# GpSimd makes the low parts of the output-projection weights in a two-layer decoder trunk

## The chip, the cores and the metric

The kernel runs on one core of one Trainium2 chip. The metric is device time in microseconds, from launch to end: the median of three runs is 1441.37 us (1439.45 to 1443.11). The profile is one further execution, which took 1445.34 us.

## What is computed

Two decoder layers run over 320 tokens (a prompt of 256 and 8 samples of 8 tokens), with 1024 features, all in fp32. Cut to what matters here, one layer is

```python
hn = rmsnorm(x, norm1_g) * (1 + sc1) + sh1
xr, yr, ga, gb, gate_a, gate_b = split(hn @ w_in)
xc = causal_depthwise_conv(xr, 4 taps)                  # and its RG-LRU scan gives hseq
ya = (gelu(yr) * hseq) @ w_branch_a                     # branch A
u  = ga * sigmoid(gb)
v  = silu(layernorm(causal_depthwise_conv(u, 31 taps)))
yb = v @ w_branch_b + b_branch_b                        # branch B
m  = sigmoid(gate_a) * ya + sigmoid(gate_b) * yb
x  = x + (1 + g1) * (m @ w_out)                         # the output chunks
hn2 = rmsnorm(x, norm2_g) * (1 + sc2) + sh2
x  = x + (1 + g2) * mixer(hn2)   # layer 0: dense SwiGLU; layer 1: top 2 of 8 experts
```

## The kernel before

Activations lie as 8 tiles of 128 features by 320 tokens. The weights come as a stream of chunks, each 128 partitions by 1024 columns of fp32 (512 KB). Each chunk gives one output tile: 8 products over the 8 tiles of the input (k = 0 to 7). A layer's mixer has 72 chunks: 0 to 47 for `w_in`, 48 to 55 for branch A, 56 to 63 for branch B (`BB` is 56) and 64 to 71 for the output projection (`WO` is 64, `PER_LAYER` is 72). Layer 0's dense SwiGLU adds 66 more.

To keep fp32 accuracy at the faster matmul rate, a chunk is split in two: ScalarE copies it to `whi` (a rounded fp32r, line 942), and another engine takes `wlo` = `raw` - `whi`, the low part. The activations are split the same way, and TensorE multiplies three times for each k: high by high, low by high, high by low (lines 623 to 625), 24 matmuls for a chunk. A few chunks (`PLAIN`: the first four, and two each of branches A and B) are multiplied unsplit.

`raw`, `whi`, `wlo` and the PSUM banks are rings of four, so chunk c reuses the place of chunk c - 4. The table `ON_POOL` says for each chunk which engine makes the low part: GpSimd (line 538, semaphore `lo_pool`) for chunks below 56 of a layer, VectorE (`chunk_low`, line 1205, semaphore `lo_dve`) for the rest. `split_ready` picks the semaphore by that table, for TensorE (before a chunk is multiplied) and for SyncE (before the place of `raw` is loaded anew); `LOW_N` holds the counts. ScalarE's copy of chunk c waits for chunk c - 4 to be multiplied and for its transfer.

Each engine runs its own list in the order in which it is written. VectorE's list in branch B is, for each of the 8 output tiles i: wait for chunk 56 + i; tmp = (PSUM + bias) * gate (line 1478); sgb = tmp + gated branch A (line 1481); xn_hi, a cast (line 1482); xn_lo, a subtraction (line 1205), which counts `m_ready`; then the low part of chunk 60 + i. In the output projection it is for each tile: wait for chunk 64 + i; the residual (lines 1335, 1337, 1340); for the first four, the low part of chunk 68 + i. TensorE's chunk 64 waits for `m_ready` k by k.

SyncE's list around it (lines 458 to 464) is: load the chunks up to 67; wait for all eight `m_ready`; fetch a 2 MB slice for layer 1 (line 461) and 1 MB of recurrent gate weights (line 463); load chunks 68 on. In layer 1 the chunks are loaded up to the last without such a wait, and behind them and `m_ready` come the first expert's weights. GpSimd's list (`mixer`, line 561) ends for a layer with the low parts up to chunk 55, and in layer 1 goes on with memsets for the experts.

Of the kernel before, what the change touches and what calls it, by code (L numbers as in the profile page):

```python
# [30 lines left out]
NT = D // P  # L31
# [15 lines left out]
RING = 4  # L47
PER_LAYER = 48 + 8 + 8 + 8
DENSE = 3 * NF
C_LAYER = (0, PER_LAYER + DENSE)  # L50
NCHUNK = 2 * PER_LAYER + DENSE
# [3 lines left out]
GG, XR, GA, GB, YR, BA, BB, WO = 0, 16, 24, 32, 40, 48, 56, 64  # L55
# [5 lines left out]
POOL_CHUNKS = BB  # L61
# [4 lines left out]
RG_AT = ({28: (0, 1), 29: (2, 3), 30: (4, 5), 31: (6, 7)}, {GA + i: (i,) for i in range(NT)})  # L66
PLAIN = [any(c - b in (0, 1, 2, 3, BA, BA + 1, BB, BB + 1) for b in C_LAYER) or GU <= c < GU + 2
         for c in range(NCHUNK)]
ON_POOL = [any(b <= c < b + POOL_CHUNKS for b in C_LAYER) and not PLAIN[c] for c in range(NCHUNK)]
LOW_N = [sum(ON_POOL[k] == ON_POOL[c] and not PLAIN[k] for k in range(c + 1)) for c in range(NCHUNK)]  # L70
HI_N = [sum(not PLAIN[k] for k in range(c + 1)) for c in range(NCHUNK)]

# [42 lines left out]
def build(nc, stream, ada, moe, cols_d, cst_d, wrg_d, x_d, rc_d, cc_d, y_o, h_o, rc_o, cc_o):  # L115
    with ExitStack() as ctx:
# [116 lines left out]
        def col(name, l, i):  # L233
            n = _COL[name, l] if l is not None else _COL[name]
            return cols[:, bass.ds(n + i, 1)]
# [118 lines left out]
        def split_ready(e, c):  # L354

            if PLAIN[c]:
                e.wait_ge(chunk_done, c + 1)
            elif ON_POOL[c]:
                e.wait_ge(lo_pool, LOW_N[c])
# [165 lines left out]
        @block.gpsimd  # L525
        def _(e):
            e.memset(ones[:], 1.0).then_inc(const_ready, 1)
            e.memset(eps[:], EPS).then_inc(const_ready, 1)
            e.memset(csil[:], 0.0).then_inc(const_ready, 1)

            def low(a, b):

                for c in range(a, b):
                    s = c % RING
                    if PLAIN[c]:
                        continue
                    e.wait_ge(hi_ready, HI_N[c])
                    e.tensor_tensor(wlo[:, s, :], raw[:, s, :], whi[:, s, :].bitcast(F32), ALU.subtract  # L538
                                    ).then_inc(lo_pool, 1)

            def pads():

                e.memset(upad[:, :, 0:PC], 0.0).then_inc(pad_ready, 1)  # L543
                e.memset(xrp[:, :, 0:PR], 0.0).then_inc(pad_ready, 1)

            def product(l, h):

                i, b0 = h // 2, h % 2 * (NB // 2)
                n = 2 * NT * l + h
                e.wait_ge(u_made, NT * l + i + 1)  # L550
                if n >= 2:
                    e.wait_ge(prod_summed, n - 1)
                a = upad[:, i, PC + TP + b0 * (PC + TS):]
                window = bass.AP(a.tensor, a.offset, [list(a.ap[0]), [PC + TS, NB // 2], [1, TS], [1, KC]])
                w0 = _COL["ccw", l] + i
                taps = cols[:, w0:w0 + (KC - 1) * NT + 1:NT].unsqueeze(1).unsqueeze(1).broadcast_to(
                    [P, NB // 2, TS, KC])
                e.tensor_tensor(prod[:, n % 2, :, :].rearrange("p (b t) k -> p b t k", b=NB // 2), window, taps,  # L558
                                ALU.mult).then_inc(prod_made, 1)

            def mixer(l, c0):

                b = C_LAYER[l]
                history = lambda buf, i, n, h: buf[:, i:i + n, h + TP:].rearrange("p i (b t) -> p i b t", b=NB)
                e.wait_ge(rc_in, 16 * 2 * (l + 1))
                for i in range(0, NT, 2):
                    e.tensor_copy(history(upad, i, 2, PC)[:, :, :, 0:PC], cc_stage[:, i:i + 2, :, :]
                                  ).then_inc(spread, 1)
                e.tensor_copy(history(xrp, 0, NT, PR)[:, :, :, 0:PR], rc_stage[:]).then_inc(spread, 1)
                e.wait_ge(spread, PIECES * (l + 1))  # L570
                for c in range(c0, BA + RING):
                    low(b + c, b + c + 1)
                    if c in PROD_AT[l]:
                        product(l, PROD_AT[l].index(c))
                e.wait_ge(u_made, NT * (l + 1))
                e.wait_ge(chunk_done, b + BA)
                e.tensor_copy(packed[:, :, 0, :], upad[:, :, TP:TP + PC]).then_inc(cc_packed, 1)
                for i in range(0, NT, 2):
                    e.tensor_copy(packed[:, i:i + 2, 1:, :], history(upad, i, 2, PC)[:, :, :, TS:TS + PC]
                                  ).then_inc(cc_packed, 1)  # L580
                low(b + BA + RING, b + BB)

            e.wait_ge(ada_rows, NA)
            pads()
            e.wait_ge(norm_ready, NT)
            low(4, 9)
            mixer(0, 9)
            c1 = C_LAYER[1]
            e.wait_ge(chunk_done, c1)
            pads()  # L590
            e.wait_ge(norm_ready, 3 * NT)
            low(c1 + 4, c1 + 10)
            mixer(1, 10)

            e.wait_ge(m_ready, 2 * NT)
            e.memset(y[:], 0.0).then_inc(acc_zero, 1)
            e.memset(wt[:], 0.0).then_inc(acc_zero, 1)
            e.wait_ge(r_pe, 2)  # L600
            e.memset(acc[:], 0.0).then_inc(acc_zero, 1)

            def pick(n):

                e.wait_ge(now_ready, n + 1)
                e.sem_inc(now_seen, 1)
                for g in range(NG):
                    e.indirect_dma_start(out=picked[:, g, :], out_offset=None, in_=rows_d[:, :],  # L608
                                         in_offset=bass.IndirectOffsetOnAxis(ap=now[:, g:g + 1], axis=0)
                                         ).then_inc(picked_landed, 16)  # L610

            e.wait_ge(rows_out, 48)
            pick(0)
            e.wait_ge(routed, 1)
            last = e.value_load(nbi[0:1, 1:2], min_val=NE - 1, max_val=NBLK - 1)
            with e.Fori(0, last) as b:
                pick(b + 1)
# [577 lines left out]
        def _(e):  # L1195
            links = [0]

            def link(ins):

                links[0] += 1  # L1200
                ins.then_inc(dve_c, 1)
                e.wait_ge(dve_c, links[0])

            def low(n, out, hi, src):
                return e.tensor_tensor(out, src, hi.bitcast(F32), ALU.subtract)  # L1205

            def chunk_low(c):

                s = c % RING
                e.wait_ge(hi_ready, HI_N[c])  # L1210
                low(1, wlo[:, s, :], whi[:, s, :], raw[:, s, :]).then_inc(lo_dve, 1)
# [120 lines left out]
            def residual(l, k, i, src, last):  # L1332

                part = samples(tmp[:, i % 2, :])
                e.tensor_tensor(part, samples(src), bc_t(mod[l][:, k + i, 1:]), ALU.mult).then_inc(dve_c, 1)
                links[0] += 1
                e.scalar_tensor_tensor(out=x[:, i, 0:TP], in0=src[:, 0:TP], scalar=mod[l][:, k + i, 0:1],
                                       in1=x[:, i, 0:TP], op0=ALU.mult, op1=ALU.add)
                e.wait_ge(dve_c, links[0])
                e.tensor_tensor(samples(x[:, i, :]), samples(x[:, i, :]), part, ALU.add  # L1340
                                ).then_inc(last, 1)
# [27 lines left out]
            for l in range(DEPTH):  # L1369
                b = C_LAYER[l]  # L1370
# [103 lines left out]
                for i in range(NT):  # L1474
                    c = b + BB + i
                    e.wait_ge(chunk_done, c + 1)
                    tm = tmp[:, i % 2, :]
                    e.scalar_tensor_tensor(out=tm, in0=ps[c % RING][:, 0:T], scalar=col("bbb", l, i), in1=sgb[:, i, :],
                                           op0=ALU.add, op1=ALU.mult).then_inc(tm_made, 1)
                    e.wait_ge(tm_made, NT * l + i + 1)  # L1480
                    link(e.tensor_tensor(sgb[:, i, :], tm, xc[:, i, :], ALU.add))
                    link(e.tensor_copy(xn_hi[:, i, :], sgb[:, i, :]))
                    low(1, xn_lo[:, i, :], xn_hi[:, i, :], sgb[:, i, :]).then_inc(m_ready, 1)
                    chunk_low(c + RING)
                for i in range(NT):
                    c = b + WO + i
                    e.wait_ge(chunk_done, c + 1)
                    residual(l, 16, i, ps[c % RING][:, 0:T], x_upd)
                    if i < NT - RING:
                        chunk_low(c + RING)  # L1490
                norm(2 * l + 1, l == 0)
                if l == 0:
                    for f in range(NF):
                        c = GU + 2 * f
# [286 lines left out]
```

## Time and profile before

| | |
|---|---|
| median of the runs | 1441.37 us (1439.45 to 1443.11) |
| the profiled execution | 1445.34 us, of which the span from first to last instruction is 1443.4 us |
| TensorE matmuls | 1344.6 us busy, 93% of the span |
| VectorE | 759.2 us, 53% |
| ScalarE | 432.6 us, 30% |
| GpSimd | 407.8 us, 28% |
| chain that ended last, by engine | TensorE 76%, VectorE 9%, GpSimd 7%, ScalarE 4%, transfers 3%, issue 2% |
| low parts, GpSimd | 100, 265.9 us |
| low parts, VectorE | 92, 112.3 us |

Busy times of different engines lie beside each other. The chain is followed back from the last instruction, at each step to what released it; only time on it can be gained or lost directly. The two layers' branch B and output projection lie at 291 to 356 us and at 890 to 952 us; the rows below come from there, and from earlier stretches in which GpSimd and VectorE both work.

### The profile page before, as it was taken

What the parts mean: (1) busy time and instruction counts of PE and PEld (TensorE: products, weight loads), DVE (VectorE), ACT (ScalarE), POOL (GpSimd) and SP (SyncE); (2) the same over time, 40 slices, a digit from 0 to 9 for tenths busy, and PEclk for the clock granted to TensorE, in tenths of its full rate; (3) what the DMA queues carried; (4) which work ended last, traced back from release to release, by engine and by line L of the source; (5) the groups of instructions that cost most, each with busy time, mean ns of one, the idle gap of its engine ahead of it and who ended that gap; (6) DMA issues with size and microseconds to landing.
All of it is one profiled execution on the core that took longest, in us unless ns stands there. A gap on an engine that the chain in (4) does not pass through costs nothing.

```text
span 1443.4 us, 29494 instructions
## 1 busy us (share of the span) xinstructions
PE 1344.6 (93%) x12616; PEld 1042.3 (72%) x12616; DVE 759.2 (53%) x1538; ACT 432.6 (30%) x700; POOL 407.8 (28%) x193
## 2 busy tenths in 40 slices
PE   4999999998899999999999879986999999999995
PEld 2789888887789998988999868974544554455543
DVE  2489999294444444346999875843232123221223
ACT  3433474542423332335347434321001000010001
POOL 0289879500000000004998971001000000000000
PEclk9999999999899999999999989976999999999998
DMA  9676523435566675424443332783799999999951
GB/s 382 257 281 248 186 92 118 166 117 204 215 251 240 250 261 173 155 91 145 134 152 126 101 112 103 243 317 137 263 382 380 385 367 384 386 391 367 378 233 37
DMA packets 118820, 332.40 MB, mean 230 GB/s; under 512 B 6576, under 2 KB 81968, under 8 KB 110416
## 3 DMA queue, kind: packets, MB, share of 16 engines
q1 hardware_dynamic: 117440, 327.67, 63.1%
q0 software_dynamic: 1296, 3.54, 0.7%
q8 instruction: 61, 1.00, 0.3%
q14 instruction: 23, 0.19, 0.0%
HBM read 326.06 MB, written 5.13 MB: 229 GB/s over the span
## 4 chain that ended last, share of the span: by engine, by line
PE 76%; DVE 9%; POOL 7%; ACT 4%; DMA 3%; issue 2%; DVEq 0%; SPq 0%; ACTq 0%; POOLq 0%
PE ps L883 18%; PE ps L623 12%; PE ps L625 11%; PE ps L624 11%; PE ps L907 9%; POOL wlo L538 5%; PE ps L689 3%; DMA raw<-in_stream 3%; PE ps L871 3%; PE ps L667 2%; POOL prod L558 2%; DVE wlo L1205 2%; PE ps L650 1%; PE ps L697 1%; ACT whi L942 1%
## 5 line engine op out<-in xcount | busy, mean ns | idle before, releaser
L623 PE MATMUL ps<-xn_hi,whi 128*128 128x320 f32 x1168 | 371.5, 318 | 24.6 <-POOL wlo L538 14.8
L624 PE MATMUL ps<-xn_lo,whi 128*128 128x320 f32 x1168 | 363.2, 311 | 0.0
L625 PE MATMUL ps<-xn_hi,wlo 128*128 128x320 f32 x1168 | 363.1, 311 | 0.0
L538 POOL TENSOR_TENSOR wlo<-raw,whi 128x1024 fp32r<-128x1024 f32 x100 | 265.9, 2687 | 92.7 <-ACT whi L942 92.4
L942 ACT ACTIVATE whi<-raw 128x1024 fp32r<-128x1024 f32 x192 | 201.9, 1058 | 209.5 <-PE ps L625 118.6
L623 PEld LDWEIGHTS ps<-xn_hi,whi 128*128 128x128 f32 x1168 | 221.6, 190 | 43.8 <-POOL wlo L538 18.4
L624 PEld LDWEIGHTS ps<-xn_lo,whi 128*128 128x128 f32 x1168 | 221.7, 190 | 1.0
L625 PEld LDWEIGHTS ps<-xn_hi,wlo 128*128 128x128 f32 x1168 | 221.6, 190 | 0.0
L1205 DVE TENSOR_TENSOR wlo<-raw,whi 128x1024 fp32r<-128x1024 f32 x92 | 112.3, 1222 | 161.9 <-ACT whi L942 161.9
L1277 DVE SCALAR_TENSOR_TENSOR ps<-upad,cols,ps 128x256 f32<-128x256 f32 x464 | 186.0, 483 | 0.0
L1649 DVE TENSOR_TENSOR acc<-acc,ps 128x320 f32<-128x320 f32 x80 | 33.6, 482 | 218.4 <-PE ps L871 218.4
L883 PE MATMUL ps<-gbuf,xg 128*32 128x352 f32 x1728 | 135.7, 467 | 1.8 <-ACT row L1175 1.8
L907 PE MATMUL ps<-dbuf,hT 128*32 128x256 f32 x2376 | 129.9, 379 | 0.0
L883 PE MATMUL ps<-ubuf,xg 128*32 128x352 f32 x1728 | 129.4, 459 | 0.0
L608 POOL DMA_INDIRECT picked<-token_rows,now x27 | 25.7, 952 | 317.7 <-DVE now L1640 299.5
L907 PEld LDWEIGHTS ps<-dbuf,hT 128*32 128x32 f32 x2376 | 77.2, 110 | 52.4 <-issue 3.0
L543 POOL MEMSET upad<- 128x240 f32 x2 | 0.6, 299 | 402.3 <-PE ps L625 369.0
L883 PEld LDWEIGHTS ps<-gbuf,xg 128*32 128x32 f32 x1728 | 54.8, 111 | 75.9 <-issue 74.5
L883 PEld LDWEIGHTS ps<-ubuf,xg 128*32 128x32 f32 x1728 | 56.2, 110 | 71.6 <-issue 71.6
L558 POOL TENSOR_TENSOR prod<-upad,cols 128x992 f32<-128x992 f32 x32 | 103.3, 3229 | 0.0
L1186 ACT ACTIVATE y<-ps 128x256 f32<-128x256 f32 x27 | 10.4, 385 | 244.2 <-PE ps L907 244.2
L1675 DVE TENSOR_TENSOR gsil<-gsil,ps 128x352 f32<-128x352 f32 x27 | 14.1, 521 | 101.0 <-PE ps L883 101.0
(252 smaller groups left out, 1711.3 us busy)
## 6 DMA issues: line engine op xcount, KB each, us to landing
raw<-in_stream SPq DMA_DIRECT2D x210, 512.0 KB, 4.0
gbuf<-in_moe SPq DMA_DIRECT2D x36, 1408.0 KB
dbuf<-in_moe SPq DMA_DIRECT2D x36, 1408.0 KB, 14.5
ubuf<-in_moe SPq DMA_DIRECT2D x36, 1408.0 KB, 15.3
ada<-in_ada SPq DMA_DIRECT2D x24, 2048.0 KB, 8.6
out_cc<-packed SPq DMA_DIRECT2D x2, 1080.0 KB, 8.4
wrg<-in_wrg SPq DMA_DIRECT2D x2, 1024.0 KB, 20.2
cc_stage<-in_cc SPq DMA_DIRECT2D x2, 960.0 KB, 7.5
```

The source lines that it names most:

```text
L538: e.tensor_tensor(wlo[:, s, :], raw[:, s, :], whi[:, s, :].bitcast(F32), ALU.subtract).then_inc(lo_pool, 1)
L558: e.tensor_tensor(prod[:, n % 2, :, :].rearrange("p (b t) k -> p b t k", b=NB // 2), window, taps, ALU.mult).then_inc(prod_made, 1)
L623: e.matmul(out, w[0], x2[0], start=start, stop=False)
L624: e.matmul(out, w[0], x2[1], start=False, stop=False)
L625: return e.matmul(out, w[1], x2[0], start=False, stop=stop)
L689: mm = e.matmul(ps[5][q:q + 32, :], csil[:, k, :], mk[:, k, :], start=k < 4, stop=k >= 4)
L871: mm = e.matmul(ps[4 + j][:, 0:T], y[32 * j:32 * j + 32, g, h * P:(h + 1) * P], wt[32 * j:32 * j + 32, g, :], start=g == 0, stop=g == NG - 1)
L883: mm = e.matmul(ps[g][32 * j:32 * j + 32, 0:GW].rearrange("p (f c) -> p f c", c=32), xg[:, g, k, :], across(buf, k, j), start=k == 0, stop ...
L907: mm = e.matmul(ps[g][32 * j:32 * j + 32, 0:DW], hT[:, g, f, :], dbuf[:, j, f, :], start=f == 0, stop=f == NFE - 1)
L942: e.activation(whi[:, s, :], raw[:, s, :], ACT.Copy).then_inc(hi_ready, 1)
L1205: return e.tensor_tensor(out, src, hi.bitcast(F32), ALU.subtract)
L1277: ins = e.scalar_tensor_tensor(out=out, in0=src, scalar=w, in1=acc, op0=ALU.mult, op1=ALU.add)
```

## The change

`ON_POOL` now also holds for chunks 64 to 71 of each layer. GpSimd's list for a layer gets their eight low parts at its end. VectorE's branch-B loop keeps the low parts of chunks 60 to 63 (i below 4), and its loop over the output tiles has none. All waits on these low parts go by the table.

```diff
-ON_POOL = [any(b <= c < b + POOL_CHUNKS for b in C_LAYER) and not PLAIN[c] for c in range(NCHUNK)]
+ON_POOL = [any(b <= c < b + POOL_CHUNKS or b + WO <= c < b + PER_LAYER for b in C_LAYER) and not PLAIN[c]
+           for c in range(NCHUNK)]
...
                 low(b + BA + RING, b + BB)
+                low(b + WO, b + PER_LAYER)
...
                     low(1, xn_lo[:, i, :], xn_hi[:, i, :], sgb[:, i, :]).then_inc(m_ready, 1)
-                    chunk_low(c + RING)
+                    if i < NT - RING:
+                        chunk_low(c + RING)
                 for i in range(NT):
                     c = b + WO + i
                     e.wait_ge(chunk_done, c + 1)
                     residual(l, 16, i, ps[c % RING][:, 0:T], x_upd)
-                    if i < NT - RING:
-                        chunk_low(c + RING)
```

## Rows read from the trace of the kernel before

**Rows 1.** Chain that ended last, layer 0: start us, us, what.

```profile
327.58 12.00 DMA raw<-in_stream
...
340.70 1.24 DVE wlo L1205
```

**Rows 2.** Timeline of TensorE (start, duration, line, out<-in; idle before and its releaser).

```profile
326.71 0.42 PE L623 MATMUL ps<-xn_hi,whi 128*128 128x320 f32 x1 [2.31 <-DVE xn_lo L1205]
...
341.98 0.42 PE L623 MATMUL ps<-xn_hi,whi 128*128 128x320 f32 x1 [2.46 <-DVE wlo L1205]
```

**Rows 3.** Timeline of SyncE's queue, layer 0, after the eighth tile.

```profile
326.73 0.33 SPq L461 DMA_DIRECT2D ada<-in_ada  x1
```

**Rows 4.** Timeline of VectorE in branch B, layer 0: fourth tile and the end.

```profile
311.51 1.22 DVE L1205 TENSOR_TENSOR wlo<-raw,whi 128x1024 fp32r<-128x1024 f32 x1
312.65 0.55 DVE L1478 SCALAR_TENSOR_TENSOR tmp<-ps,cols,sgb 128x320 f32<-128x320 f32 x1
313.23 0.49 DVE L1481 TENSOR_TENSOR sgb<-tmp,xc 128x320 f32<-128x320 f32 x1
313.75 0.33 DVE L1482 CAST xn_hi<-sgb 128x320 fp32r<-128x320 f32 x1
314.12 0.49 DVE L1205 TENSOR_TENSOR xn_lo<-sgb,xn_hi 128x320 fp32r<-128x320 f32 x1
314.53 1.22 DVE L1205 TENSOR_TENSOR wlo<-raw,whi 128x1024 fp32r<-128x1024 f32 x1
...
326.16 0.49 DVE L1205 TENSOR_TENSOR xn_lo<-sgb,xn_hi 128x320 fp32r<-128x320 f32 x1
```

**Rows 5.** Timeline of ScalarE, the same stretch: whi of chunks 64 and 67.

```profile
310.71 1.06 ACT L942 ACTIVATE whi<-raw 128x1024 fp32r<-128x1024 f32 x1 [2.45 <-PE ps L625]
...
321.27 1.06 ACT L942 ACTIVATE whi<-raw 128x1024 fp32r<-128x1024 f32 x1 [2.46 <-PE ps L625]
```

**Rows 6.** Timelines of ScalarE, VectorE and TensorE, the same places in layer 1.

```profile
911.27 1.06 ACT L942 ACTIVATE whi<-raw 128x1024 fp32r<-128x1024 f32 x1 [2.15 <-PE ps L625]
...
911.53 0.55 DVE L1478 SCALAR_TENSOR_TENSOR tmp<-ps,cols,sgb 128x320 f32<-128x320 f32 x1
...
925.03 0.49 DVE L1205 TENSOR_TENSOR xn_lo<-sgb,xn_hi 128x320 fp32r<-128x320 f32 x1
...
925.58 0.42 PE L623 MATMUL ps<-xn_hi,whi 128*128 128x320 f32 x1 [0.78 <-DVE xn_lo L1205]
```

**Rows 7.** Single lines, whole span: durations in ns as min/median/max, first and last start.

```profile
L538 POOL TENSOR_TENSOR wlo<-raw,whi x100: 2343/2417/7562, 51.2 to 871.5; 128x1024 fp32r<-128x1024 f32 x100
...
L1205 DVE TENSOR_TENSOR wlo<-raw,whi x92: 1216/1221/1227, 292.4 to 938.0; 128x1024 fp32r<-128x1024 f32 x92
...
L1277 DVE SCALAR_TENSOR_TENSOR ps<-upad,cols,ps x464: 468/483/496, 63.6 to 863.2; 128x256 f32<-128x256 f32 x155
```

**Rows 8.** Timelines of GpSimd and VectorE, layer 0.

```profile
214.62 7.37 POOL L538 TENSOR_TENSOR wlo<-raw,whi 128x1024 fp32r<-128x1024 f32 x2
...
214.75 4.96 DVE L1391 TENSOR_TENSOR bb<-bb,xc 128x2560 f32<-128x2560 f32 x1
...
236.96 2.32 DVE L1402 TENSOR_TENSOR hlast<-ab,cols 128x64 f32<-128x64 f32 x1
...
249.32 2.17 DVE L1410 COPY hlast<-xc 128x8 f32<-128x8 f32 x1
...
268.99 7.13 POOL L538 TENSOR_TENSOR wlo<-raw,whi 128x1024 fp32r<-128x1024 f32 x3 [2.11 <-ACT whi L942]
...
300.75 2.82 DVE L1473 TENSOR_TENSOR xc<-xc,sga 128x2560 f32<-128x2560 f32 x1
```

**Rows 9.** Two stretches (columns: us; busy PE, PEld, DVE, ACT, POOL; PEclk; DMA), and TensorE's timeline.

```profile
327.00:331.00 4.00, 4.00 (x19) 4.00 (x19) 1.45 (x4) 0.00 (x0) 0.00 (x0) 0.57 0.87 270
...
388.60:392.00 3.40, 3.33 (x13) 3.33 (x14) 3.33 (x6) 2.39 (x4) 0.00 (x0) 0.52 1.02 436
...
388.67 0.64 PE L623 MATMUL ps<-xn_hi,whi 128*128 128x320 f32 x1 [4.13 <-DVE wlo L1205]
```

## Prediction

> **What bounds the kernel now.** Read first the chain of waits around the end of layer 0's branch B. From 327.58 us it is one transfer of 12.00 us, and then VectorE's low part at 340.70 [rows 1]: the raw weights of output chunk 68. TensorE's timeline shows both stalls there: 2.31 us for the last tile of the mixed activations (`xn_lo`) inside chunk 64, and 2.46 us for the low part of chunk 68 [rows 2]. SyncE issues the 2 MB `ada` slice 0.08 us after the last `xn_lo` ends (326.16 + 0.49 = 326.65), then `wrg`, then chunk 68 [rows 3]. So the moment at which VectorE finishes its eighth tile of branch B (call it M) sets the transfer, and what follows M (12.00 us of transfer, whi, low part) sets chunk 68 and the rest of layer 0. A microsecond at M is a microsecond of the program.
>
> VectorE's own timeline says what M is made of [rows 4]. A tile takes tmp, sgb, xn_hi, xn_lo and then one low part of 1024 columns; it starts every 3.02 us (311.51, 314.53), of which the low part holds 1.12 (311.51 to the next start, 312.65). TensorE's chunk takes 3.52 us, read from ScalarE, which starts the whi of chunks 64 to 67 when chunks 60 to 63 end: 310.71, 314.23, 317.75, 321.27 (the first and last of four are shown) [rows 5]. Chunk 63 is done by 321.2, yet M is at 326.65: VectorE is late by itself.
>
> In layer 1 no transfer stands behind M; there M is 925.03 + 0.49 = 925.5, and TensorE waits 0.78 us for it, then runs on [rows 6].
>
> **What is removed.** Sixteen low parts leave VectorE, eight in each layer, at 1.22 us each [rows 7]. Those of chunks 64, 65 and 66 lie before M: 3 x 1.12 = 3.4 us off VectorE's queue in each layer. That of 67 lies behind M, and those of 68 to 71 lie between residuals: off the path, but for 68's in layer 0.
>
> **What is added.** GpSimd makes them, at 2.42 us (median; least 2.34) [rows 7]. It has nothing left in layer 0 after 276.1 [rows 8], so each starts when its whi is there. Chunk 64 is needed at 321.0 and has its whi at 310.71 + 1.06 = 311.8; alone, the slower low part would be hidden by three chunks of 3.52 us. Only chunk 68's in layer 0 is not hidden: 2.42 for 1.22, +1.2 us. GpSimd's memsets of `y` and `wt` in layer 1 come behind its low parts, and nothing wants them before the experts. SyncE's loads of chunks 68 to 71 wait for low parts 64 to 67, now on GpSimd, which by the steps below end before M, and those of 72 to 75 for 68 to 71; these bring what is wanted only after norm 1.
>
> **The cost that does not show in the counts.** GpSimd and VectorE never both worked on low parts in branch B. Where they did overlap, the timeline shows them taking turns [rows 8]. GpSimd's pair of low parts at 214.62 takes 7.37 us instead of 4.8. VectorE's product of two SBUF tiles, 2560 columns, takes 4.96 us at 214.75 and 2.82 at 300.75 with GpSimd idle. A product of only 64 columns takes 2.32 us at 236.96, where 320 columns take 0.49 in branch B; a copy of 8 columns takes 2.17 at 249.32. So an instruction of VectorE with two SBUF inputs, or a copy, waits for a running low part to end, and a waiting one of GpSimd goes in next. Taps that read PSUM and one SBUF tile keep to 468 to 496 ns through all of it [rows 7].
>
> The Trainium skill says the same in SBUF — State Buffer, section Who interferes with whom: a VectorE instruction with two SBUF inputs contends with GpSimd's reads, a copy or cast in a 2-port mode too, and whichever issued first holds the pair for its whole length. By that rule the sum is the forecast's; without it, it is the first rival's. The rows above side with the rule.
>
> Of a tile in branch B, tmp reads PSUM (free, 0.58 us to the next start), and sgb, xn_hi, xn_lo and the remaining low part can be held up. No row shows the cast xn_hi against GpSimd; I take it as the copy. If it passes freely, the hold moves 0.36 us on to xn_lo.
>
> **Layer 0, step by step** [rows 4, 5]. Low part 64 is ready to run at 311.8, waits for VectorE's 62 until 312.65, runs to 315.0; sgb of tile 4, due at 313.23, waits 1.77. Low part 65 (whi at 315.29) takes the port after that sgb, 315.45 to 317.85: xn_hi waits 2.33. VectorE's 63 then ends at 319.75, so TensorE too waits some 2 us for chunk 63 (hidden, since M is later still). Low part 66 (whi at 318.81) runs 319.75 to 322.1: sgb of tile 5 waits 1.77. Low part 67 (its whi waits for chunk 63, now 323.4) runs 324.75 to 327.1: xn_lo of tile 6 waits 2.26. Sum 8.1, less the 3.4 removed: M is 4.7 later, at 331.3. With the slower low part 68, chunk 68 starts 4.7 + 1.2 = 5.9 us later.
>
> **Layer 1** [rows 6]. VectorE stands 1.7 us earlier against TensorE than in layer 0 (tile 4 at 911.53, whi of 64 at 911.27, 0.26 apart where layer 0 has 1.94). The same steps give holds of 2.30 (xn_hi of tile 4), 1.79 (sgb of 5), 2.28 (xn_hi of 5) and 1.94 (sgb of 6): 8.3 less 3.4, so M, and with it the last matmuls of chunk 64, move 4.9 us. Low parts 68 to 71 have a full chunk of time each. The holds on the residuals' last addition (two SBUF tiles) are hidden as well: low part 71 ends before chunk 71 starts.
>
> **TensorE's clock.** After the 2.31 us wait the granted clock was 0.57 for 327 to 331, so mostly at the lower level of 1.2 GHz, and 0.52 for 388.6 to 392, behind a wait of 4.13 us [rows 9]; after the 2.46 us wait matmuls came at full rate. In 388.6 to 392, 13 matmuls took 3.40 us, where a chunk's 24 take 3.52 at the upper level: 3.40 - 13 x 0.147 = 1.5 us lost. Before, layer 0's slow stretch was hidden by the transfer. Now chunks 65 to 67 end between 342.3 and 343.8 and chunk 68 starts near 347.9, a gap of 4 us or more like that before 388.67: I take the full 1.5. In layer 1 the waits come in three pieces with matmuls between; bounds 0 and 1.5, I take 0.8.
>
> **Sum.** 5.9 + 1.5 + 4.9 + 0.8 = +13.1 us. The profiled execution took 1445.3 us (span 1443.4 and 1.9 around it), 4.0 above the median of the runs, 1441.4; carried over, 1458.4 for it, and 1454.5 for the median. Bounds: if VectorE kept the port until tmp each time, every hold would be 1.77, so 7.1 - 3.4 = 3.7 a layer; with 1.2 and no clock loss +8.6, 1450.0. If every hold were a whole 2.42: 9.7 - 3.4 = 6.3 a layer, with 1.2 and 3.0 for the clock +16.8, 1458.2.
>
> **Rivals.** *VectorE is relieved and nothing is lost.* If the low parts ran side by side, tile 8 would start when chunk 63 ends, 321.2, and M be 323.2: 3.4 earlier, less 1.2, so -2.2 in layer 0. In layer 1 the wait of 0.78 and its restart, some 0.9, vanish. -3.1: 1438.3, not slower. For it: M stands on VectorE alone in both layers. Against it: every overlap in rows 8. It decides if holds stay under 0.85 us each (3.4 over four). Chance 0.06.
>
> *The holds only eat the gain.* GpSimd's low parts fall on tmp and the time in which VectorE waits for a chunk. Holds of 0.85 leave M where it was; layer 0 keeps the +1.2 of chunk 68: 1442.6. Against it: VectorE never waits for a chunk between 303 and 326, so tmp's 0.58 is the only cover. Chance 0.06.
>
> *Half of the holds count*, as low parts 66 and 67 come behind a stalled TensorE and find tile 8 nearly through: two holds of 2.3 less 3.4 a layer, 1.2 each, with 1.2 and the clock's 0.8: +4.4, 1445.8. Chance 0.08.
>
> That the change doesn't do what it says is not open: every wait on these chunks goes by the table it edits.
>
> **Numbers.** The forecast's own mechanism has 0.80, from 1450 to 1458. The range reaches down to the half case: 1446 to 1459. About 0.3%, 4.3 us, is what can be told from no change here: slower by more is the forecast and most of the half case, 0.88; within 0.3%, 0.10; faster, the end of the first rival, 0.02.
>
> **What would show it.** The low parts should count 116 on GpSimd and 76 on VectorE. In branch B, sgb, xn_hi or xn_lo of tiles 4 to 6 should take 2.2 to 2.8 us where a low part of GpSimd runs, and tmp stay at 0.55. SyncE's `ada` issue should come near 331.4 and chunk 68's matmuls near 347.9. Layer 1's wait inside chunk 64 should total some 5.7 us. Wrong if these instructions keep their 0.33 to 0.49 us (first rival), or if M moves by under 2 us.

## The result and the profile after

The changed kernel takes 1452.88 us (median of 15 runs, 1450.04 to 1455.55) against 1441.97 us for the kernel before beside it (15 runs): a ratio of 1.0073, 95% interval 1.0062 to 1.0084, or 10.9 us more. The forecast was 1454.5 us, in a range from 1446 to 1459.

The work moved as the diff says. The two lines that make low parts, in the list of costliest groups (line, engine, operation, tiles, shapes, count | busy us, mean ns of one | idle time before them and what ended it):

```profile
L539 POOL TENSOR_TENSOR wlo<-raw,whi 128x1024 fp32r<-128x1024 f32 x116 | 304.9, 2645 | 199.9 <-ACT whi L944 199.6
...
L1207 DVE TENSOR_TENSOR wlo<-raw,whi 128x1024 fp32r<-128x1024 f32 x76 | 92.7, 1222 | 146.4 <-ACT whi L944 146.4
```

There are 116 on GpSimd and 76 on VectorE, where there were 100 and 92 [rows 7]. VectorE is busy 16 x 1.22 = 19.5 us less with low parts, and the program is longer. The reason stands in VectorE's timeline of layer 0's branch B, tiles 4 to 6 and the end of the last (start, duration, line, out<-in):

```profile
309.59 0.54 DVE L1480 SCALAR_TENSOR_TENSOR tmp<-ps,cols,sgb 128x320 f32<-128x320 f32 x1
310.17 0.49 DVE L1483 TENSOR_TENSOR sgb<-tmp,xc 128x320 f32<-128x320 f32 x1
310.70 2.42 DVE L1484 CAST xn_hi<-sgb 128x320 fp32r<-128x320 f32 x1
313.15 0.49 DVE L1207 TENSOR_TENSOR xn_lo<-sgb,xn_hi 128x320 fp32r<-128x320 f32 x1
313.56 1.22 DVE L1207 TENSOR_TENSOR wlo<-raw,whi 128x1024 fp32r<-128x1024 f32 x1
314.70 0.54 DVE L1480 SCALAR_TENSOR_TENSOR tmp<-ps,cols,sgb 128x320 f32<-128x320 f32 x1
315.28 2.13 DVE L1483 TENSOR_TENSOR sgb<-tmp,xc 128x320 f32<-128x320 f32 x1
317.44 0.33 DVE L1484 CAST xn_hi<-sgb 128x320 fp32r<-128x320 f32 x1
317.80 2.58 DVE L1207 TENSOR_TENSOR xn_lo<-sgb,xn_hi 128x320 fp32r<-128x320 f32 x1
...
321.40 2.36 DVE L1484 CAST xn_hi<-sgb 128x320 fp32r<-128x320 f32 x1
...
327.54 0.49 DVE L1207 TENSOR_TENSOR xn_lo<-sgb,xn_hi 128x320 fp32r<-128x320 f32 x1
```

GpSimd's timeline, the same stretch (in brackets: idle before, and its releaser), has low parts 64 to 67:

```profile
310.48 2.46 POOL L539 TENSOR_TENSOR wlo<-raw,whi 128x1024 fp32r<-128x1024 f32 x1 [37.67 <-ACT whi L944]
...
314.00 3.05 POOL L539 TENSOR_TENSOR wlo<-raw,whi 128x1024 fp32r<-128x1024 f32 x1 [1.07 <-ACT whi L944]
...
317.53 2.50 POOL L539 TENSOR_TENSOR wlo<-raw,whi 128x1024 fp32r<-128x1024 f32 x1 [0.47 <-ACT whi L944]
...
321.04 2.53 POOL L539 TENSOR_TENSOR wlo<-raw,whi 128x1024 fp32r<-128x1024 f32 x1 [1.01 <-ACT whi L944]
```

Put the two side by side. Each of the four low parts holds exactly one instruction of VectorE until it has ended: the cast of tile 4 (2.42 us where it takes 0.33), sgb of tile 5 (2.13 for 0.49), xn_lo of tile 5 (2.58 for 0.49) and the cast of tile 6 (2.36 for 0.33). `tmp`, which reads PSUM, keeps its 0.54 us beside them. The holds are 2.09 + 1.64 + 2.09 + 2.03 = 7.85 us; the three low parts that left VectorE before M gave back 3.39.

Two executions differ by some us in places where the two kernels do the same: what lies ahead of layer 0's branch B ran 3.05 us shorter in the profile of after than in that of before, and what lies between layer 0's last row in the table below and layer 1's first ran 2.46 us shorter. So M and what follows it are counted from the start of branch B's first `tmp`, in each profile (timelines of VectorE, TensorE and ScalarE; the last square of x, line 967 of before, marks the end of a layer's mixer):

| us after the first `tmp` of branch B | before | after | difference |
|---|---|---|---|
| layer 0: first `tmp` at | 303.61 | 300.55 | |
| M | 23.04 | 27.48 | +4.44 |
| chunk 68's first matmul | 38.37 | 42.97 | +4.60 |
| last square of x | 53.53 | 58.14 | +4.61 |
| layer 1: first `tmp` at | 902.48 | 901.57 | |
| M | 23.04 | 27.50 | +4.46 |
| chunk 65 done | 27.36 | 33.81 | +6.45 |
| last square of x | 49.26 | 55.71 | +6.45 |

4.61 + 6.45 = 11.1 us, against 10.9 measured (8.9 to 12.1 by the interval): the two branch B's, with the output projections behind them, account for the loss. That the two figures agree to 0.2 us is luck: one transfer in layer 0 alone differs by 1.0 us between the two profiles (see below). TensorE's timeline of after shows where it waits (the last three lines are layer 1):

```profile
324.34 0.41 PE L625 MATMUL ps<-xn_hi,whi 128*128 128x320 f32 x1 [2.34 <-DVE xn_lo L1207]
...
328.09 0.64 PE L625 MATMUL ps<-xn_hi,whi 128*128 128x320 f32 x1 [0.70 <-DVE xn_lo L1207]
...
343.52 0.42 PE L625 MATMUL ps<-xn_hi,whi 128*128 128x320 f32 x1 [2.04 <-POOL wlo L539]
...
925.37 0.41 PE L625 MATMUL ps<-xn_hi,whi 128*128 128x320 f32 x1 [2.35 <-DVE xn_lo L1207]
927.25 0.64 PE L625 MATMUL ps<-xn_hi,whi 128*128 128x320 f32 x1 [1.17 <-DVE xn_lo L1207]
929.12 0.64 PE L625 MATMUL ps<-xn_hi,whi 128*128 128x320 f32 x1 [0.71 <-DVE xn_lo L1207]
```

Chunk 64 now waits for the last three tiles in turn, in both layers; in layer 1 the one wait of 0.78 us [rows 6] has become 2.35 + 1.17 + 0.71 = 4.2 us. The clock follows (stretches of after: us; busy us of PE, PEld, DVE, ACT, POOL with counts; granted clock; DMA share, GB/s):

```profile
326.00:332.75 6.75, 5.83 (x20) 5.43 (x21) 2.68 (x8) 0.00 (x0) 0.00 (x0) 0.50 0.56 182
343.50:347.00 3.50, 3.48 (x24) 3.48 (x24) 0.05 (x1) 3.04 (x6) 3.50 (x2) 1.00 0.56 163
926.80:933.50 6.70, 5.55 (x19) 5.15 (x20) 2.91 (x8) 1.06 (x1) 1.97 (x1) 0.50 0.45 147
934.00:939.00 5.00, 5.00 (x37) 5.00 (x35) 0.84 (x4) 1.46 (x3) 2.42 (x1) 1.00 1.06 379
```

From behind the first of the three waits the granted clock is 0.50 (the lower level, 1.2 GHz) for 6.7 us in each layer, over the rest of chunk 64 and most of chunk 65, and then 1.00 again. In layer 0 the transfer of chunk 68's weights hides this; in layer 1 nothing does, and the 4.46 us of M become 6.45. After chunk 68's wait of 2.04 us the clock is 1.00 (second line).

### The profile page after: what moved, and what is told of

It reads as the page before. It is cut to its first block, busy times and chain, and to the rows that moved or that the text cites. A ratio compares the mean times of both kernels' runs of the same rounds, so it can differ in the third digit from the quotient of the medians.

```text
span 1449.2 us, 29494 instructions
## 1 busy us (share of the span) xinstructions
PE 1345.6 (93%) x12616; PEld 1042.7 (72%) x12616; DVE 758.2 (52%) x1522; ACT 432.3 (30%) x700; POOL 447.9 (31%) x209
## 3 DMA queue, kind: packets, MB, share of 16 engines
q0 software_dynamic: 1296, 3.54, 0.7%
## 4 chain that ended last, share of the span: by engine, by line
PE 76%; DVE 9%; POOL 7%; ACT 3%; DMA 3%; issue 2%; SPq 0%; DVEq 0%; ACTq 0%; POOLq 0%
PE ps L885 18%; PE ps L625 12%; PE ps L627 11%; PE ps L626 11%; PE ps L909 9%; POOL wlo L539 5%; PE ps L691 3%; PE ps L669 3%; PE ps L873 3%; DMA raw<-in_stream 2%; POOL prod L559 2%; PE ps L699 1%; DVE wlo L1207 1%; PE ps L652 1%; ACT whi L944 1%
## 5 line engine op out<-in xcount | busy, mean ns | idle before, releaser
L539 POOL TENSOR_TENSOR wlo<-raw,whi 128x1024 fp32r<-128x1024 f32 x116 | 304.9, 2645 | 199.9 <-ACT whi L944 199.6
L1207 DVE TENSOR_TENSOR wlo<-raw,whi 128x1024 fp32r<-128x1024 f32 x76 | 92.7, 1222 | 146.4 <-ACT whi L944 146.4
```

## Experiments

The theory: GpSimd's low parts of chunks 64 to 67 hold VectorE's two-input instructions and casts, M moves, and that is nearly the whole loss, since of those of 68 to 71 only chunk 68's in layer 0 costs anything (1.2 us). The rivals: the slower low parts themselves delay TensorE; 68 to 71 count, by chunk 68; what holds VectorE is any instruction of GpSimd, not one that reads. All ratios are against the kernel before, with 95% intervals, and M is given in us behind the first `tmp` of branch B (before: 23.04). Chunks and tiles are counted as in the prediction.

**Only low parts 64 to 67 on GpSimd.** VectorE makes 68 to 71 between the residuals, as before. The edit is against the changed kernel:

```diff
-ON_POOL = [any(b <= c < b + POOL_CHUNKS or b + WO <= c < b + PER_LAYER for b in C_LAYER) and not PLAIN[c]
+ON_POOL = [any(b <= c < b + POOL_CHUNKS or b + WO <= c < b + WO + RING for b in C_LAYER) and not PLAIN[c]
...
-                low(b + WO, b + PER_LAYER)
+                low(b + WO, b + WO + RING)
...
```

> GpSimd makes only the low parts of chunks 64 to 67, which fall beside VectorE's branch B; VectorE keeps 68 to 71. Theory (holds at the SBUF port in branch B move the eighth tile): nearly the whole cost stays, the +10.9 us of the change less the 1.2 us by which GpSimd's low part 68 is slower, so +9 to +10.5 against the kernel before, with sgb, xn_hi or xn_lo at 2.1 to 2.6 us four times in each layer. Rival (GpSimd is simply the slower engine, and the cost goes with the number of low parts moved): about half, +5.

Measured: ratio 1.0087 (1.0058 to 1.0116), 12.5 us more. The holds are those of the change to 0.01 us (cast 2.42, sgb 2.13, xn_lo 2.59, cast 2.36), M +27.51. By the profile the last square is 3.53 us later than before in layer 0 and 6.48 in layer 1, 10.0 together, within the measured interval (8.4 to 16.7). So the first four carry nearly the whole loss. What the slower low part 68 costs shows beside it: VectorE makes it here, and chunk 68 starts at +41.90 where the change has 42.97, 1.07 us earlier.

```profile
343.98 0.41 PE L625 MATMUL ps<-xn_hi,whi 128*128 128x320 f32 x1 [1.00 <-DVE wlo L1207]
```

**Only low parts 68 to 71 on GpSimd**: the same edit with `b + WO + RING <= c < b + PER_LAYER`.

> GpSimd makes only the low parts of chunks 68 to 71, when branch B is over. Theory (holds): VectorE's branch B is as before, so only chunk 68 of layer 0 starts later, by 2.4 - 1.2 = 1.2 us: 0 to +1.5 us against the kernel before. Rival (slower engine, cost by number): +5.

Measured: ratio 1.0002 (0.9979 to 1.0025): no difference clear of the noise. M is at +23.05. TensorE's timeline at chunk 68, layer 0:

```profile
340.88 0.64 PE L625 MATMUL ps<-xn_hi,whi 128*128 128x320 f32 x1 [4.79 <-POOL wlo L539]
```

The slower low part 68 does lie at the end of that wait, and the 0.64 us of the matmul shows the lower clock behind it. By this profile layer 0's last square is at +55.84, 2.31 us later than before, and layer 1's as before (49.28). That this doesn't show in the median is within the interval (-3.0 to +3.6 us): the cost is small, and it is not shown to be nothing.

**An extra subtraction beside VectorE.** From the kernel before: VectorE makes all its low parts, and GpSimd subtracts 1024 columns into a scratch tile, read by nobody, at the whi of each of chunks 64 to 67. No work is left out; no low part has moved. (The semaphore `beside` only keeps the scratch tile's users apart.)

```diff
+                for c in range(b + WO, b + WO + RING):
+                    e.wait_ge(hi_ready, HI_N[c])
...
+                    e.tensor_tensor(prod[:].rearrange("p a b k -> p (a b k)")[:, 0:CH], cols[:, 0:CH], cols[:, 0:CH], ALU.subtract).then_inc(beside, 1)
```

> VectorE makes all low parts as before; GpSimd makes, when the high parts of chunks 64 to 67 are there, a subtraction of the same size from and to tiles that nobody waits for (an extra, its result is not used). Theory (holds): nothing is taken off VectorE, and four holds of 2.0 us come on, so the eighth tile is some 8 us later in each layer, and with the lower clock in layer 1 the kernel is 15 to 20 us slower than before. Rival (the low part made late by GpSimd is what TensorE waits for): nobody waits for these, so within 1 us of before.

Measured: ratio 1.0092 (1.0062 to 1.0122), 13 us more, with no work of VectorE moved. Expected was more, since I took the subtraction to last 2.42 us; reading the same tile twice it took 1.89. GpSimd's and VectorE's timelines, layer 0 (branch B starts 6.15 us later in this profile than in that of before):

```profile
319.75 1.89 POOL L589 TENSOR_TENSOR prod<-cols 128x1024 f32<-128x1024 f32 x1 [37.68 <-ACT whi L951]
```
```profile
319.91 1.92 DVE L1492 CAST xn_hi<-sgb 128x320 fp32r<-128x320 f32 x1
...
323.99 1.60 DVE L1491 TENSOR_TENSOR sgb<-tmp,xc 128x320 f32<-128x320 f32 x1
...
328.11 1.61 DVE L1491 TENSOR_TENSOR sgb<-tmp,xc 128x320 f32<-128x320 f32 x1
...
330.52 2.92 DVE L1215 TENSOR_TENSOR wlo<-raw,whi 128x1024 fp32r<-128x1024 f32 x1
```

The cast starts 0.16 us into the subtraction and ends 0.19 us after it. The four holds (the cast of tile 4, sgb of tiles 5 and 6, and VectorE's own low part of chunk 65, 2.92 us for 1.22) are 1.59 + 1.11 + 1.12 + 1.70 = 5.52 us, and M moved by 5.52 in both layers. The loss needs neither a wait on a low part of GpSimd nor work that changed its engine: a GpSimd instruction that reads SBUF beside VectorE is enough.

**The same place, but GpSimd only writes**: the subtraction becomes a memset of 1984 columns, 1.75 us.

```diff
-                    e.tensor_tensor(prod[:].rearrange("p a b k -> p (a b k)")[:, 0:CH], cols[:, 0:CH], cols[:, 0:CH], ALU.subtract).then_inc(beside, 1)
+                    e.memset(prod[:].rearrange("p a b k -> p (a b k)"), 0.0).then_inc(beside, 1)
```

> As the kernel with the extra subtraction, but GpSimd's extra instruction is a memset of 1984 columns at the same four moments (about 1.75 us by the rows of its other memsets): it writes SBUF and reads nothing. If only GpSimd's reads hold VectorE's instructions with two inputs, sgb, xn_lo and the low parts keep 0.49 and 1.22 us, and at most the cast xn_hi is held: 0 to +4 us. If any instruction of GpSimd holds VectorE, four holds of 1.2 to 1.7 us in each layer: +9 to +14 us.

Measured: ratio 1.0040 (1.0021 to 1.0059), 5.8 us more. GpSimd's and VectorE's timelines, layer 0, tiles 4 and 5:

```profile
312.36 1.75 POOL L589 MEMSET prod<- 128x1984 f32 x1 [37.62 <-ACT whi L951]
315.82 1.76 POOL L589 MEMSET prod<- 128x1984 f32 x1 [1.71 <-ACT whi L951]
```
```profile
312.54 1.75 DVE L1492 CAST xn_hi<-sgb 128x320 fp32r<-128x320 f32 x1
...
316.45 0.49 DVE L1491 TENSOR_TENSOR sgb<-tmp,xc 128x320 f32<-128x320 f32 x1
316.98 0.78 DVE L1492 CAST xn_hi<-sgb 128x320 fp32r<-128x320 f32 x1
```

The second memset runs from 315.82 to 317.58. sgb, with two SBUF inputs, starts and ends inside it in its own 0.49 us; the cast behind it ends only when the memset does. The four casts take 1.75, 0.78, 0.84 and 0.83 us, 2.9 more than 4 x 0.33, and M moves 2.9 in each layer. The loss lies between the two forecasts: all four memsets held something, but only casts. By the profile the last square is 1.65 us later in layer 0, where the transfer behind M was the shortest of all profiles (11.64 us from the issue of `ada` to chunk 68's whi, 12.88 before), and 5.58 in layer 1: 7.2, within the measured interval (3.0 to 8.5). So the two kinds of VectorE instruction are held by different things: a product or difference of two SBUF tiles by a GpSimd instruction that reads, a cast by either. The Trainium skill, SBUF — State Buffer, section Who interferes with whom, draws the line at the same place: two SBUF inputs contend with a GpSimd instruction's reads, a copy or cast in a 2-port mode with any instruction of it. These two runs agree with that; which mode the cast runs in, no run here shows.

**One layer at a time.** The changed kernel with the edit in layer 0 alone:

```diff
+ON_POOL = [any(b <= c < b + POOL_CHUNKS for b in C_LAYER) and not PLAIN[c]
+           or C_LAYER[0] + WO <= c < C_LAYER[0] + PER_LAYER for c in range(NCHUNK)]
...
+                if l == 0:
+                    low(b + WO, b + PER_LAYER)
...
```

> The change in layer 0 alone (GpSimd makes its low parts 64 to 71; layer 1 as before). By the trace of the changed kernel, chunk 68 starts 42.97 us after branch B's first tile there and 38.37 in the kernel before: +4.6 us against before if that is the whole of layer 0's cost. If the lower clock or the slower low part 68 cost as forecast, +7.4.

Measured: ratio 1.0036 (1.0013 to 1.0058), 5.2 us. And in layer 1 alone (`C_LAYER[1]`, `l == 1`):

> The change in layer 1 alone. By the trace of the changed kernel the eighth tile ends 4.5 us later after branch B's first tile than before, and chunk 65 is done 6.3 us after that instead of 4.3 (lower clock): +6.4 us against before. By the forecast +5.7. The two single-layer kernels should add up to the change's +10.9.

Measured: ratio 1.0037 (1.0012 to 1.0061), 5.3 us. The two add up to the change (0.73%). The intervals, some 3.3 us to each side, hold the trace's 4.6 and 6.45 and also the forecast's 7.4 and 5.7: the runs show that each layer has about half, and the split by terms is read from the traces alone. In their profiles the last square moves by 4.92 us in the changed layer 0 and by 6.46 in the changed layer 1. Layer 1 left as before stays at 49.25; layer 0 left as before is at 52.53, 1.0 us earlier than in the profile of before, so that layer 0's figures hold to about 1 us.

**The changed kernel without the transfer behind M.** SyncE issues the raw weights of chunks 68 to 71 ahead of the 2 MB slice and the gate's weights, so that M no longer sets chunk 68:

```diff
-            load(BB, WO + 4)
+            load(BB, PER_LAYER)
...
-            load(WO + 4, GU + 4)
+            load(PER_LAYER, GU + 4)
```

> The changed kernel, but SyncE fetches chunks 68 to 71 ahead of the 2 MB slice and the gate weights, so that the eighth tile of branch B no longer sets chunk 68's transfer in layer 0. If the tile acts through the transfer alone, layer 0's cost goes: 4.6 us off the changed kernel, +6.3 against before. If the late tile holds TensorE by itself as well (chunk 67 ended at 341.5 and chunk 68 started at 343.5 in the changed kernel), only the gap goes: 2.0 us off, +8.9 against before.

Measured: ratio 1.0078 (1.0056 to 1.0101), 11.2 us more: the time shows no gain. +8.9 lies within the interval (8.1 to 14.6), +6.3 does not. The trace has a gain in layer 0: chunk 68 waits for nothing, and the last square is at +54.84 (58.14 in the change, 53.53 before). Of these 3.3 us 1.3 are gone again by layer 1's first `tmp`, which comes 544.20 us after that square here and 542.88 in the change. The two ratios, this one's and the change's, differ by 0.7 us the other way with some 3.6 us of uncertainty: a gain of 3.3 is just outside what the times allow, one of 2.0 is not, and whether there is any stays open. What the run does show is the alignment that I had forecast for layer 0. GpSimd's, VectorE's and TensorE's timelines:

```profile
311.35 3.15 POOL L539 TENSOR_TENSOR wlo<-raw,whi 128x1024 fp32r<-128x1024 f32 x1 [35.90 <-ACT whi L944]
```
```profile
312.73 2.12 DVE L1483 TENSOR_TENSOR sgb<-tmp,xc 128x320 f32<-128x320 f32 x1
314.89 2.57 DVE L1484 CAST xn_hi<-sgb 128x320 fp32r<-128x320 f32 x1
...
319.61 2.09 DVE L1483 TENSOR_TENSOR sgb<-tmp,xc 128x320 f32<-128x320 f32 x1
...
325.85 2.62 DVE L1207 TENSOR_TENSOR xn_lo<-sgb,xn_hi 128x320 fp32r<-128x320 f32 x1
```
```profile
319.17 0.42 PE L625 MATMUL ps<-q_hi,whi 128*128 128x320 f32 x1 [2.02 <-DVE wlo L1207]
```

Other instructions are caught: sgb and the cast of tile 4 and sgb of tile 5, and TensorE waits 2.02 us for chunk 63, as in the forecast's steps; the fourth is xn_lo, but of tile 7 and not 6. The holds are 7.60 us, and M is at +27.23 all the same. Which instruction a low part catches depends on how the engines stand to each other; what it costs hardly does in these two patterns (7.60 and 7.85 us).

**The relief without GpSimd.** If three low parts before M are what makes VectorE late, they can go behind M on VectorE itself. From the kernel before: those of chunks 65 to 67 come after the eighth tile.

```diff
-                    chunk_low(c + RING)
+                    if i < RING + 1:
+                        chunk_low(c + RING)
+                for c in range(b + WO + 1, b + WO + RING):
+                    chunk_low(c)
```

> All low parts stay on VectorE as before, but those of chunks 65, 66 and 67 come behind the eighth tile of branch B instead of between tiles. Theory (the eighth tile sets the transfer in layer 0 and chunk 64's end in layer 1, and VectorE's queue sets the eighth tile): it is 2 x 1.12 = 2.2 us earlier, which layer 0 gets whole and layer 1 up to its 0.9 us of waiting: -3.1 us against before. Rival (TensorE then waits for low part 65 instead): within 1 us of before.

Measured: ratio 0.9977 (0.9960 to 0.9993), 3.3 us less. M is at +21.25 in both layers, 1.8 us earlier, and chunk 68 then comes behind a longer wait, at the lower clock (TensorE's timeline, layer 0, and the stretch behind it):

```profile
338.48 0.64 PE L623 MATMUL ps<-xn_hi,whi 128*128 128x320 f32 x1 [3.20 <-DVE wlo L1205]
```
```profile
338.40:342.00 3.60, 3.52 (x13) 3.52 (x14) 3.60 (x10) 3.04 (x6) 0.00 (x0) 0.50 0.63 178
```

That gap is the transfer's. Chunk 68 starts 1.84 us earlier than before, but the lower clock behind the wait takes that back: layer 0's last square is at +54.39, 0.86 later than before, and layer 1's at 48.23, 1.03 earlier. So the profile does not show where the 3.3 us come from, and that the time came out near the forecast of 3.1 does not confirm the forecast for layer 0. The last run takes both edits, the low parts behind M and the raw weights of 68 to 71 first.

> As the kernel with the late low parts, and SyncE fetches chunks 68 to 71 ahead of the 2 MB slice and the gate weights. Theory: in layer 0 chunks 64 to 71 then run without the gap before chunk 68; chunk 71 ends near 325.7 + 7 x 3.52 = 350.3 instead of 356.2, so -5.9 there and -0.9 in layer 1: -6.8 us against before. Rival (the slice comes too late for layer 1's modulation, or the next chunks wait instead): -3 or less.

Measured: 1435.05 us, ratio 0.9946 (0.9931 to 0.9962), 7.8 us less than before and faster than both kernels. In layer 0 the last square of x is at +47.67 (before 53.53), in layer 1 at +48.23 (before 49.26): 6.9 us. TensorE's and VectorE's timelines, layer 0:

```profile
324.43 0.41 PE L623 MATMUL ps<-xn_hi,whi 128*128 128x320 f32 x1 [0.17 <-DVE xn_lo L1205]
...
325.57 0.41 PE L623 MATMUL ps<-xn_hi,whi 128*128 128x320 f32 x1 [0.43 <-DVE wlo L1205]
```
```profile
323.89 0.49 DVE L1205 TENSOR_TENSOR xn_lo<-sgb,xn_hi 128x320 fp32r<-128x320 f32 x1
324.30 3.49 DVE L1205 TENSOR_TENSOR wlo<-raw,whi 128x1024 fp32r<-128x1024 f32 x3
```

The wait of 2.31 us [rows 2] is down to 0.17, and that of 2.46 before chunk 68 is gone. The 0.43 us are a new wait, for the low part of chunk 65, the first of the three behind M. Three low parts in a row on VectorE, alone, take 3.49 us; on GpSimd the four of the same stretch cost VectorE 7.85.

## Why the prediction was right, and where its terms were off

**M.** Forecast 4.7 and 4.9 us later, measured 4.44 and 4.46: the holds were 7.85 us in each layer, against 8.1 and 8.3. That a waiting low part goes in as soon as VectorE's instruction ends, that `tmp` passes, and that a cast is held like a product of two tiles (taken from a copy of 8 columns, since no row had the cast) all held. The last was the step with the least behind it; the cast of tile 4 shows it beside a low part, and the memset shows a cast held by itself. One reading was off without moving the sum: a low part's share of a tile is 1.14 us by the rows (311.51 to 312.65), not 1.12, and three of them are still 3.4.

**Layer 0's own pattern.** Forecast was the catch of sgb 4, xn_hi 4, sgb 5 and xn_lo 6, and a wait for chunk 63. In the profile of after layer 0 followed the pattern that I had given for layer 1 (whi of chunk 64 at 309.34, `tmp` of tile 4 at 309.59, 0.25 apart as in [rows 6]). What had shifted it is TensorE's clock just ahead of branch B (a stretch of after, then one of before):

```profile
288.50:291.75 3.25, 3.25 (x8) 2.01 (x7) 3.18 (x8) 3.25 (x7) 0.00 (x0) 0.50 0.02 5
```
```profile
285.00:300.00 15.00, 12.95 (x59) 9.61 (x60) 11.69 (x28) 10.99 (x17) 0.00 (x0) 1.00 0.12 36
```

In all eleven profiles the offset is 0.25 or 0.26 us where TensorE ran at the lower level there, and 1.92 to 1.95 where it did not. Three of the four holds of the forecast pattern came in another run, with M 0.25 us off. The step was right in kind, and its 1.94 us of offset was a property of one execution.

**From M to chunk 68.** Forecast +5.9, that is M and 1.2 for the slower low part; measured +4.60. The slower low part cost its 1.2 us (from whi's start to the matmul 3.54 us, where it was 2.37), but the transfers ahead of it ended sooner after M. SyncE's queue and ScalarE's timeline:

```profile
328.12 0.33 SPq L462 DMA_DIRECT2D ada<-in_ada  x1
```
```profile
339.98 1.06 ACT L944 ACTIVATE whi<-raw 128x1024 fp32r<-128x1024 f32 x1 [19.01 <-DMA raw<-in_stream]
```

From the issue of `ada` to the whi of chunk 68 it is 11.86 us here and was 12.88 before (326.73 [rows 3] to 339.61). Over the other profiles in which that order stands it is 11.64 to 12.82, and 11.86 in the run in which only layer 1 is changed. So the row of 12.00 us [rows 1] was a long one of its kind, and most of the gain of 1.0 is no effect of the change. The five profiles in which M is late in layer 0 have 11.64 to 12.18, the other four 11.86 to 12.88; whether a later M shortens this stretch by some tenths stays open. The issue itself was forecast near 331.4; less the 3.05 us by which this execution was early, that is 328.3, and it came at 328.12.

**TensorE's clock, layer 0.** Forecast 1.5 us lost behind a gap of 4 us before chunk 68; none was lost. The mis-sized step is the gap, which was 2.04 us, and it was off at both ends. Chunk 67 ended at 341.48, 13.45 us after M, where 11.0 to 12.5 had been forecast, since the rest of chunk 64 and most of chunk 65 ran at the lower clock; and chunk 68 came 15.49 us after M and not 16.6. In the traces of this case the granted clock fell to 0.50 behind waits of 2.02 (chunk 63 in the run above), 2.31, 3.20, 4.13 and 4.79 us; behind waits of 2.04, 2.41 and 2.46 before chunk 68 it stayed at 1.00. Between 2.0 and 2.5 us the length of the wait alone doesn't say which it will be, and what decides it is open. Together layer 0 was forecast at 7.4 and came to 4.6.

**TensorE's clock, layer 1.** Forecast 0.8, taken between 0 and 1.5; measured 6.45 - 4.46 = 2.0, outside these bounds. I had taken the slow stretch's price from a single wait. Behind the single wait of 2.31 us in the kernel before the clock was at the lower level for some 3.3 us; behind three waits with few matmuls between them it was so for 6.7 us, twice as long (stretch of before):

```profile
327.00:330.25 3.25, 3.25 (x14) 3.25 (x14) 1.45 (x4) 0.00 (x0) 0.00 (x0) 0.50 0.84 232
```

Layer 1 was forecast at 5.7 and came to 6.45.

**Sum.** 13.1 was forecast and 11.1 came. Layer 0: -0.3 (M), -1.0 (transfer) and -1.5 (clock) make 4.6 of 7.4; layer 1: -0.4 (M) and +1.2 (clock) make 6.45 of 5.7. The large misses, three of one microsecond or more, partly cancel, and the one of -1.0 is mostly the long transfer of one execution: against the 52.53 us of layer 0 in the run with only layer 1 changed, layer 0's cost is 5.6 and not 4.6. That the time came within 1.6 us of the forecast is in that part luck; the mechanism, four holds that outweigh three low parts, is not. The first two rivals wanted holds under 0.85 us each; they were 1.64 to 2.09. The third wanted only two holds to count; all four did, as low part 67, too, found tile 6 and not the last one.

## What to carry to other kernels

Before elementwise work goes to GpSimd, look on VectorE's timeline for what will run beside it: every instruction there with two SBUF inputs, and every cast, can wait out what is left of a GpSimd instruction, so here four small ones cost more (7.85 us) than the three that left (3.39). `tmp`, which reads PSUM, kept its 0.54 us beside them. Where the engine is late only up to one point, move its work behind that point on the same engine first, and then ask what transfer was queued behind that point: here the two together took 7.8 us off, where the change added 10.9.

## What the runs showed that was not expected

A subtraction of 1024 columns on GpSimd takes 1.89 us when both inputs are the same tile and 2.46 (the first in the list above) when they are two; both start as sgb of tile 4 ends, and the columns and the output's size are equal. Whether it is the second tile or the output's type that costs was not tried.

A memset holds a cast until it ends (1.75 us, where the cast takes 0.33) and lets a product of two SBUF tiles through at full speed, so the two instructions of one tile, 0.5 us apart, are held by different kinds of neighbours.

Up to branch B the two kernels run the same program, and their executions still differed by 3.05 us there; 2.5 of it is one chunk near 38 us, 6.55 us against 4.05, by TensorE's clock. Another stretch at the lower clock, just ahead of branch B, shifted which instruction is held without shifting the loss. So two traces are compared from a common event, not from the start of the span.
